# A hybrid attention and state-space block on 8 cores: the stretch from the u products to the gates is rebuilt, with its tables made by VectorE

**Profiler page.** The page is one execution under the profiler, slowest core; times in us unless marked ns, Lnnn a source line. Parts: engine busy times, 40 slices in busy tenths (PEclk is TensorE's granted clock), DMA queues, the critical chain, the costliest instruction groups (busy, mean ns, idle before and its releaser), DMA issues.

```text
span 531.7 us, 9077 instructions; the slowest of 8 cores (526.8 to 531.7 us)
## 1 busy us (share of the span) xinstructions
PE 471.3 (89%) x3553; PEld 445.8 (84%) x3553; DVE 415.8 (78%) x716; ACT 289.1 (54%) x501; POOL 146.4 (28%) x104
## 2 busy tenths in 40 slices
PE   6998839998969999169997999989999999999992
PEld 5776828887869999159996999989999999999991
DVE  3689986899998979984347968999878878854535
ACT  5675517065313575058886466857667657644340
POOL 2334954159999658033000000000000000010002
PEclk9999879999979999779999999999999999999997
DMA  8999316332233345114346445545566556565622
GB/s 234 331 332 319 98 35 162 100 97 69 73 100 95 110 125 186 48 39 120 93 148 229 151 166 171 187 158 159 175 184 195 167 193 181 182 193 185 187 67 79
DMA packets 31298, 81.38 MB, mean 153 GB/s; under 512 B 9048, under 2 KB 12920, under 8 KB 31128
## 3 DMA queue, kind: packets, MB, share of 16 engines
q1 hardware_dynamic: 28240, 79.30, 47.8%
q10 hardware_dynamic: 3016, 1.51, 1.0%
HBM read 77.90 MB, written 1.44 MB: 149 GB/s over the span
## 4 chain that ended last, share of the span: by engine, by line
PE 53%; DVE 32%; DMA 6%; issue 4%; ACT 3%; SPq 1%; DVEq 0%
PE ps L604 16%; PE ps L606 16%; PE ps L605 16%; DVE scanned L1430 4%; DMA stage<-in_xn 3%; DVE h_lo L1363 2%; DMA unit_raw<-in_xpt 2%; DVE power_a L460 1%; DVE powers L463 1%; DVE power_b L461 1%; DVE state_in_blocks L1352 1%; PE ps L713 1%; PE ps L678 1%; ACT stage L830 1%; DVE tmp_a L1327 1%
## 5 line engine op out<-in xcount | busy, mean ns | idle before, releaser
L830 ACT ACTIVATE unit_hi<-unit_raw 128x1024 fp32r<-128x1024 f32 (+1 forms) x121 | 126.5, 1047 | 47.8 <-DMA unit_raw<-in_wu 40.5
L1207 DVE TENSOR_TENSOR unit_lo<-unit_raw,unit_hi 128x1024 fp32r<-128x1024 f32 (+1 forms) x85 | 103.1, 1216 | 37.8 <-ACT unit_hi L830 37.7
L547 POOL TENSOR_TENSOR unit_lo<-unit_raw,unit_hi 128x1024 fp32r<-128x1024 f32 x35 | 87.6, 2511 | 87.5 <-ACT unit_hi L830 86.7
L604 PE MATMUL ps<-h2n_hi,unit_hi 128*128 128x258 f32 x304 | 86.1, 283 | 2.4 <-issue 2.4
L606 PE MATMUL ps<-h2n_hi,unit_lo 128*128 128x258 f32 x304 | 86.0, 283 | 0.0
L605 PE MATMUL ps<-h2n_lo,unit_hi 128*128 128x258 f32 x304 | 85.3, 281 | 0.0
L604 PE MATMUL ps<-h_hi,unit_hi 128*128 128x260 f32 (+2 forms) x224 | 67.2, 300 | 0.0
L593 POOL TENSOR_SCALAR x<-x,params 128x256 f32<-128x256 f32 x3 | 3.2, 1061 | 231.7 <-ACT sq L830 231.7
L606 PE MATMUL ps<-h_hi,unit_lo 128*128 128x260 f32 (+2 forms) x224 | 65.3, 291 | 0.0
L605 PE MATMUL ps<-h_lo,unit_hi 128*128 128x260 f32 (+2 forms) x224 | 65.1, 291 | 0.0
L604 PEld LDWEIGHTS ps<-h2n_hi,unit_hi 128*128 128x128 f32 x304 | 57.2, 188 | 2.7 <-issue 2.6
(11 more groups left out here) (309 smaller groups left out, 1139.5 us busy)
## 6 DMA issues: line engine op xcount, KB each, us to landing
unit_raw<-in_wu SPq DMA_DIRECT2D x106, 512.0 KB, 3.9
stage<-in_xn SPq DMA_DIRECT2D x17, 512.0 KB, 16.1
unit_raw<-in_xpt SPq DMA_DIRECT2D x14, 512.0 KB, 12.0
wu_raw<-in_wu SPq DMA_DIRECT2D x4, 512.0 KB, 8.1
x_ext<-in_xe SPq DMA_DIRECT2D x1, 1536.0 KB, 15.6
x<-in_xe SPq DMA_DIRECT2D x1, 1040.0 KB, 7.7
out<-x ACTq DMA_DIRECT2D x5, 128.0 KB, 2.0
u_steps<-u_feature SPq DMA_DIRECT2D x16, 32.5 KB, 3.0
```

The lines of the kernel that those rows point to most:

```text
L547: nc.gpsimd.tensor_tensor(slot_lo[b][:, :, :], slot_raw[b][:, :, :], f(slot_hi[b][:, :, :]), ALU.subtract).then_inc(unit_ready[b], 1)
L604: mm(out, lh, rh, start=first, stop=False)
L830: return nc.scalar.activation(out, in_, func, **kw)
L1207: tt(slot_lo[b][:, c, :], slot_raw[b][:, c, :], f(slot_hi[b][:, c, :]), ALU.subtract).then_inc(unit_ready[b], 1)
```

**Old kernel.**

- device time, median of 3: 532.7 us (531.47 to 534.55)
- profiled execution: its time, and its span: 533.46 us, 531.7 us
- TensorE matmul busy: 471.3 us (89%)
- VectorE busy: 415.8 us (78%)
- ScalarE busy: 289.1 us (54%)
- GpSimd busy: 146.4 us (28%)
- chain that ended last: TensorE 53%, VectorE 32%, DMA 6%
- low half of a unit on VectorE (line 1207): 1216 ns, 85 times
- low half of a unit on GpSimd (line 547): 2511 ns, 35 times
- 66 to 80 us: TensorE, VectorE busy, granted clock: 5.06 us, 12.57 us, 0.72
- 213 to 226 us: the same: 1.62 us, 12.10 us, 0.73
- 226 to 240 us: the same: 9.12 us, 12.61 us, 0.77
- 188 to 213 us: TensorE, VectorE, GpSimd busy: 25.00 us, 24.16 us, 17.11 us

**Computes.**

```python
h = rms_norm(x, norm_mix); z = h @ w_in              # D = 1024
q, k, v, u, g = split(z)                             # 512 | 128 | 128 | 512 | 2 x 1024
branch_a = window_attention(q, k, v, sinks, bias) @ w_attn_branch
# S5: 32 groups x 64 complex states, 16 channels in each group
a  = exp(lam * dt); bb = (a - 1) / lam * b
h_t = a * h_{t-1} + bb @ u_t                         # over all 2048 frames
y  = gelu(Re(c @ h_t) + d * u); y = y * sigmoid(y @ w_glu + b_glu)
branch_b = y @ w_ssm_branch
x = x + (sigmoid(g_a) * branch_a + sigmoid(g_b) * branch_b) @ w_out
x = x + down(gelu(gate) * val), with val, gate = causal_conv3(rms_norm(x) @ w_up)
return rms_norm(x, norm_final)                       # all in float32
```

**Change tried.** Low halves of units 2 to 9 and of the gates' units from the second gate on go from GpSimd to VectorE; GpSimd keeps those of units 10 to 20 and two clearings. Both tables are made by VectorE ahead of the "v2" sums, in steps of at most 32. The u products leave the banks through ScalarE, and VectorE scales them in one instruction. The items "rr", "tab" and "b2" stand behind products pre 7 and pre 8 in place of u 3, and ScalarE leaves pre 7 to pre 10 in their banks until the v1 items are through. Tile sums go over eight groups at a time in place of four. The 32 scans become two, over a table of rho with zeros at the starts. ScalarE clears three tiles that GpSimd cleared. The polynomial of exp has fused steps.

```diff
-DVE_FROM = PRE + W_A1 - W_K
-DVE_UNITS = {DVE_UNIT} | set(range(DVE_FROM, UNITS))
+DVE_FROM = PRE + W_GATE - W_K + 1
+DVE_EARLY = HALFPRE + 2
+DVE_UNITS = set(range(DVE_UNIT, DVE_EARLY + 1)) | set(range(DVE_FROM, UNITS))
...
-AFTER = {("u", 3): [("rel", 0), ("rr", 0)] + [("tab", i) for i in range(8)] + [("b2", 0)],
-         ("pre", 7): [("v1", i) for i in range(4)], ("pre", 8): [("v1", 4), ("v1", 5)], ("pre", 9): [("v1", 6), ("v1", 7)],
+AFTER = {("u", 3): [("rel", 0)], ("pre", 7): [("rr", 0)] + [("tab", i) for i in range(4)],
+         ("pre", 8): [("tab", i) for i in range(4, 8)] + [("b2", 0)],
+         ("pre", 9): [("v1", i) for i in range(4)], ("pre", 10): [("v1", i) for i in range(4, 8)],
...
-         ("pre", 13): [("v2", 0), ("v2", 1)], ("k", 0): [("v2", 2), ("v2", 3)], ("q", 0): [("v2", 4), ("v2", 5)],
-         ("q", 1): [("v2", 6), ("v2", 7)], ("q", 2): [("st", 0)], ("q", 3): [("st", 1)], ("v", 0): [("st", 2)],
+         ("k", 0): [("v2", 0), ("v2", 1)], ("q", 0): [("v2", 2), ("v2", 3)], ("q", 1): [("v2", 4), ("v2", 5)],
+         ("q", 2): [("v2", 6), ("v2", 7), ("st", 0)], ("q", 3): [("st", 1)], ("v", 0): [("st", 2)],
...
-PHASE_CHUNK = 16
+PHASE_CHUNK = 32
... GpSimd: power_step of ph and pj, xr_lo, and the clearing of wsrc, cpblk and tmat leave it
... ScalarE
+            def zero(flat):
+                return copy(flat, bc(ones[:, 0:1], [P, flat.shape[1]]), scale=0.0)
...
+                if (kind, n) == ("pre", HELD):
+                    wait_side(act, ("v1", 7))
+                    for held in range(HALFPRE, HELD + 1):
+                        pre_out(held)
... VectorE: unit_low(2) to unit_low(8) and xr_lo between its steps up to the powers, then
             own_norm()
+            unit_low(DVE_EARLY)
...
-            for i in range(4):
+            for i in range(0, 8, 2):
                 tile_sums("v1", i)
...
+            table(ph, NST + 1)
+            table(pj, PRE)
+
+            for i in range(0, 8, 2):
                 tile_sums("v2", i)
... in the loop over the "st" items
+                if i:
+                    lows(unit_of("gate", i))
...
-            for a in range(PAIRS):
-                for ri in range(2):
-                    ins = v.tensor_tensor_scan(scan[:, ri, a, :], bc(s["rho"][:, a:a + 1], [P, NST]), rot[:, ri, a, :], gri[:, ri, a:a + 1],
-                                               ALU.mult, ALU.add)
+            order.mark(v.tensor_copy(rho_t[:, :, 1:], bc(s["rho"].unsqueeze(2), [P, PAIRS, NST - 1])))
+            order.mark(v.memset(rho_t[:, :, 0], 0.0))
+            link(tt(gri[:, :, :], gri[:, :, :], bc(s["rho"].unsqueeze(1), [P, 2, PAIRS]), ALU.mult))
+            link(tt(rot[:, :, :, 0], rot[:, :, :, 0], gri[:, :, :], ALU.add))
+            for ri in range(2):
+                ins = v.tensor_tensor_scan(scan[:, ri, :, :].rearrange("p a n -> p (a n)"), rho_t[:, :, :].rearrange("p a n -> p (a n)"),
+                                           rot[:, ri, :, :].rearrange("p a n -> p (a n)"), 0.0, ALU.mult, ALU.add)
...
+            skip()
             for n in range(2 * KD):
-                if n == QK_GATE + 2:
-                    skip()
+                lows(unit_of("gate", n) + LOOK)
```

More of the change, by code:

```diff
@@ L67 @@
 OWN_AT = HALFPRE
+HELD = HALFPRE + 3
 R_GROUPS = ((0, 3), (3, OWN_AT), (OWN_AT, OWN_AT + OWN), (OWN_AT + OWN, PRE + OWN))
@@ L160 @@
 SIDE[("ssq2", 0)], SIDE[("ssq3", 0)] = _n, _n + 1
+assert all(SIDE[(_k, _i)] % 2 == 0 for _k in ("v1", "v2") for _i in range(0, 8, 2))
 U4_UNIT = HALFPRE + SLOTS
@@ L165 @@
 Y_UNIT = PRE + W_GATE - W_K + Y_GATE + SLOTS
-PHASES_UNIT = HALFPRE + 1
-PHASE_CHUNK = 16
+PHASE_CHUNK = 32
 def doubling_steps(end, chunk):
@@ L249, in build @@
         R_S5 = R_U4 + size([PAIRS, NST])
-        ph_a, ph_b = row(R_BB, R_XE, *((n, [2, PAIRS, PHASE_CHUNK], F32) for n in ("phase_a", "phase_b")))
         bbblk, = row(R_BB, R_XE, ("bb_blocks", [PAIRS, 2, PC], F32))
@@ L267, in build @@
         h_hi, tmp_a, tmp_b = row(R_XR, R_W, ("h_hi", [KD, EXT], F32R), ("tmp_a", [2, 4, NST], F32), ("tmp_b", [2, 4, NST], F32))
+        rho_t = at("rho_table", R_XR + size([KD, EXT]), [PAIRS, NST])
         places = [R_TAB + 4 * K * i for i in range(RING0)] + [R_W + 4 * K * i for i in range(RING)] + [R_ROT, R_ROT + 4 * K, R_BB]
@@ L363, in build @@
         angle_ready, sin_ready = sem("angles_ready"), sem("sines_ready")
-        phase1_ready, ph_ready = sem("first_phase_ready"), sem("phases_ready")
-        pow_ready, pj1_ready, pj_ready = sem("powers_ready"), sem("first_tile_power_ready"), sem("tile_powers_ready")
+        pow_ready = sem("powers_ready")
         bb_ready = sem("bb_ready")
@@ L505, in _ @@
                     if j == 0:
-                        sp.wait_ge(u_ready, KS)
+                        sp.wait_ge(u_ready, 1)
                         sp.wait_ge(nat_st, 16)
@@ L549, in _ @@
             tt = nc.gpsimd.tensor_tensor
[L550 to L555, removed]
             for u in range(UNITS):
                 low(u)
[L558 to L580, removed]
+                if u == DVE_EARLY + 1:
+                    pool.wait_ge(pre_sq, STAGES)
+                    nc.gpsimd.memset(bbblk[:, :, :, :], 0.0).then_inc(bz, 1)
                 if u == PRE + 2:
@@ L583, in _ @@
                     nc.gpsimd.memset(qT[:, 0, :, 0:CH - HALO], 0.0).then_inc(qz, 1)
[L584 to L587, removed]
             for m in range(POOL_OUT):
@@ L660, in small @@
                     for g in range(4):
-                        ins = mm(ps[:, b, g * HALFPRE * SC:(g + 1) * HALFPRE * SC].rearrange("p (j c) -> p j c", c=SC),
+                        ins = mm(ps[:, b, g * P:g * P + HALFPRE * SC].rearrange("p (j c) -> p j c", c=SC),
                                  tab[:, 4 * i + g, :, :].rearrange("p r s -> p (r s)"), utok[:, :, (4 * i + g) * SC:(4 * i + g + 1) * SC],
@@ L975, in gelu, with pre_out @@
                 copy(zc[c % 4][1][:, :], zc[c % 4][1][:, :], ACT.Gelu_apprx_tanh).then_inc(gelu_ready, 1)
+            def pre_out(n):
+                g = NUMBER[("pre", n)]
+                wait_product(act, g)
+                col = n if n < OWN_AT else n + OWN
+                act.wait_ge(pre_r, 1 + [lo <= col < hi for lo, hi in R_GROUPS].index(True))
+                copy(utok[:, n % HALFPRE, :], ps[:, bank_of(g), :], scale=rpre[:, col:col + 1]).then_inc(bank_free[bank_of(g)], 1)
             def table_ahead(func):
@@ L1007, in _ @@
                     if n == 0:
-                        pre_root(2)
                         pre_squares(PRE)
+                    wait_product(act, g)
+                    copy(uT[:, n, :, :].rearrange("p t n -> p n t"), ps[:, b, 0:M].rearrange("p (n t) -> p n t", t=STEP)).then_inc(free, 1)
                 elif kind == "pre":
+                    if n == 3:
+                        act.wait_ge(xe_in, 16)
+                        copy(xr_hi[:, :, :], xe[:, :, LEAD:]).then_inc(xr_half, 1)
                     if n < len(SQUARED):
@@ L1013, in _ @@
                     if n == 2:
+                        high(ahead)
                         act.wait_ge(angle_ready, 1)
@@ L1018, in _ @@
                         pre_root(1)
[L1019 to L1029, removed]
+                    if n < HALFPRE or n > HELD:
+                        pre_out(n)
                     high(ahead)
                     if n == HALFPRE + 2:
+                        act.wait_ge(pool_set, 1)
+                        wait_side(act, ("tab", 7))
+                        zero(wsrc[:, :, :, :, :, :].rearrange("p a k t g c -> p (a k t g c)")).then_inc(wz, 1)
                         act.wait_ge(xn_ready, 1)
@@ L1048, in _ @@
                     act.sem_inc(vt_ready, 1)
+                    wait_side(act, ("v2", 7))
+                    zero(cpblk[:, :, :, :, :, :].rearrange("p r a l g c -> p (r a l g c)")).then_inc(cz, 1)
+                    zero(tmat[:, :, :].rearrange("p a n -> p (a n)")).then_inc(tz, 1)
                     act.wait_ge(bz, 1)
@@ L1134, in _ @@
                     small(item)
+                if (kind, n) == ("u", KS - 1):
+                    pre_root(2)
+                if (kind, n) == ("pre", HALFPRE + 1):
+                    pre_squares(PRE + OWN)
+                    pre_root(3)
+                if (kind, n) == ("pre", HELD):
+                    wait_side(act, ("v1", 7))
+                    for held in range(HALFPRE, HELD + 1):
+                        pre_out(held)
         @block.vector
@@ L1152, in exp_of @@
                 link(stt(r, k, -1.4286068203094172e-06, r, ALU.mult, ALU.add))
[L1153 to L1158, removed]
+                order.mark(ts(e2[:, :], k, 127.0, 8388608.0, ALU.add, ALU.mult))
+                link(ts(e, r, 1.0 / 5040, None, ALU.mult))
+                for c in (1.0 / 720, 1.0 / 120, 1.0 / 24, 1.0 / 6, 0.5, 1.0):
+                    link(stt(e, e, c, r, ALU.add, ALU.mult))
+                link(stt(out, e, 1.0, e2[:, :].bitcast(F32), ALU.add, ALU.mult))
```

(54 more changed lines are left out.)

**Forecast.** VectorE was taken to set the pace up to 240 us, with TensorE's 29 us of waits the most to win. With 41 us added against 44 removed, shorter waits and a steadier clock were to give 516 us (506 to 529).

**After the run.** Change in run time: +0.63%.

The changed kernel takes 536.42 us (median of 7 runs, 534.92 to 570.25) beside 532.36 us before (7 runs, 531.47 to 534.55). The ratio is 1.0063, with a 95% interval of 1.004 to 1.0086: slower by 0.6%, where 516 us were forecast. The run of 570.25 us is one in which the cores of one die had a granted clock of 0.81 to 0.84 in place of some 0.95; all ratios here leave such runs out.

The account below looks back on a forecast made before the run.

Parts of the forecast that it names:

- The tables fill VectorE's waits for TensorE, some 8 us.: Ahead of and within the v2 sums: VectorE's waits there, some 8 us, were to be filled by making both tables.
- The logits should come some 12 to 15 us earlier.: At the attention: with VectorE's waits filled, its first logits were to come some 12 to 15 us earlier.
- The waits that were forecast to go: TensorE's waits: 8.9 us for the "rr" diagonals and 4.0 for xr's low half go; 4.9 at the attention shrinks by 3.
- The tables at "about 14 us": Work added to VectorE: both tables, worked out from 1225 ns for 1024 elements and less for short steps, about 14 us.
- Ten low halves ahead of the logits as a cost of 12 us: Work added to VectorE ahead of the first logits: ten low halves at 1.2 us, within 22 us that include eight early ones.
- So 16 us go: Work removed from VectorE: 32 scans of 22.8 us become two of some 5 us plus a table of 1.5 us.
- The steadier clock adds a little.: The clock falls near TensorE's gaps, so fewer gaps were to give a small further gain, with no size given.
- The strongest way to the other side: Tables and ten low halves ahead of the scan, gates starve, stretching stays: 540 us; slower by over 0.5% had chance 0.08.

**Why the prediction was wrong.**

It forecast 516 us (506 to 529) for a kernel that took 532.4 us before, and 536.4 us were measured. The main cause: VectorE computes the phase and tile-power tables in its own order right where TensorE needs it. They hold it for 20.0 us, TensorE waits 15.9 us for a bank that VectorE has yet to free, and nothing covers it. The bank is needed for the "v2" items, the state sums of the earlier tiles. With the tables' computation left out and all else as changed, the kernel took 518.6 us; with the tables on GpSimd, 520.1 us. So something near the forecast came about only with the tables off VectorE.

- **"The tables fill VectorE's waits for TensorE, some 8 us."** This is the step that failed: there was nothing to fill. On the slowest core before the change VectorE idled 0.2 us ahead of its v2 sums and never within them, then 1.2 us at the state items and 2.6 us at the start-state item. It was TensorE that waited at the v2 items, 4.1 us. In the changed kernel with the tables' computation left out, VectorE did not wait for TensorE at the place of the tables or within the v2 sums either. So the tables cost their whole length: without them the first product of branch a came 17.3 us earlier, which is about their 20.0 us less the 2.7 us in which VectorE then clears them. Putting them behind the v2 sums, where they took 14.0 us, covered them no better: TensorE waited 9.3 us at a state item, and the kernel took 529.9 us. From 25 us to its first logits VectorE did less work than before (170.5 beside 178.7 us on core 1), but it idled 29.1 us there beside 15.1: the two engines took turns. Its longest wait, 6.7 us for transposes that TensorE could only make after waiting 10.1 us for VectorE, stands ahead of the output states and so ahead of the tables in program order, where they cannot fill it.
- **"The logits should come some 12 to 15 us earlier."** They came 3.4 us later: 223.9 us in the mean of eight cores beside 220.5 before. With the tables' computation left out they came at 206.6 us, 13.9 us earlier than before, which is what was forecast with the tables made. The sum was made at that one point. VectorE's balance up to the logits says when TensorE's wait there ends, but the change also altered the earlier points where TensorE needs VectorE, and each became a wait of its own: 10.1 us at the transposes of the blocks, 15.9 us at the v2 items, 7.2 us at gate 5.
- **The waits that were forecast to go did go**: the one for the diagonals (8.9 us), the one for the low half of xr (4.0), and both at the logits (11.4 and 4.9, of which the second was forecast only to shrink by 3). This part was right, and in the kernel with its tables on GpSimd, which is 2.4% faster than the one before, these four waits are gone too.
- **The tables at "about 14 us"** was the right size for their own work: 14.0 us when they run while GpSimd is idle. Where the change puts them, they meet three low halves of GpSimd and take 20.0 us. The forecast priced them from products that ran alone and did not ask what GpSimd does in that stretch. Even the 14.0 us cost the kernel some 11 us: with the tables behind the v2 sums it took 529.9 us beside the 518.6 us of the kernel that only clears them in 2.7 us.
- **Ten low halves ahead of the logits as a cost of 12 us** was the wrong way round in its effect. With the gates' low halves back on GpSimd, the kernel took 544.4 us, 8 us more, since they then run beside VectorE's state products and stretch these from 0.4 to 0.7 us to 2.5 to 2.9 us.
- **"So 16 us go" for the scans.** The two scans took 4.54 us as forecast (5 us), but the 12 us of excess in the old ones belonged to the meeting with GpSimd, not to the scans, and no run shows it gone while GpSimd makes its low halves in that stretch. With the two scans alone put into the kernel before, they took 8.80 us, the instructions behind them were stretched, and 2.5 us were won.
- **"The steadier clock adds a little."** It did not come. The mean granted clock from 25 to 226 us was 0.91 after and 0.92 before on core 1. From 164 to 170 us, right behind the wait of 15.9 us, it was 0.53, near the lower of TensorE's two levels (1.2 of 2.4 GHz), and two v2 items took 3.73 us there beside 1.93 us ahead of the wait.
- **The strongest way to the other side** named the tables in VectorE's order and gave 540 us, close to what came, but it counted gates starving for low halves beside them. That wait was 7.2 us and stood unchanged in the kernel without tables. With the gates' low halves on GpSimd it fell to 3.8 us, but other waits grew. No run removed it alone, so its worth is open. The forecast gave this whole direction a chance of 0.08.

The wait of 10.1 us for the blocks was looked at too. Building the blocks ahead of the last four v1 sums left the time where it was (4.4 us over the kernel before, beside 4.1), because TensorE then waits for the banks of those sums.

**What to carry to other kernels.**

Where two engines feed each other in fixed orders, make the sum at every point where one hands over to the other, and not at the last one: work moved into an order costs its full length if it stands ahead of a hand-over for which the other engine has nothing else left to do. Before moving work off a slow engine, look whether that engine's work was on any path: with these tables on GpSimd the kernel took 520.1 us, with them on VectorE 536.4 us. Read the waits at a hand-over in both directions before counting on idle time there. And when an instruction looks slow, compare its shortest execution with its mean; if the excess comes from a neighbour engine, merging instructions passes the excess on to the next ones, and moving the neighbour's work away is what removed it here.

**What the runs showed of the hardware.**

In the changed kernel three of VectorE's products stood still for most of the GpSimd product that they met, whatever their own size: 32 elements took 2.00 us instead of 0.22, 128 took 2.40 instead of 0.30, 512 took 2.83 instead of 0.68, each time with a GpSimd low half of 2.4 to 3.2 us at the same moment. The Trainium skill, page "SBUF — State Buffer", section "SBUF: two separate sides", says that the port pair which VectorE and GpSimd share is an exclusive lock held for a whole instruction and not a split of bandwidth. The added 1.8 to 2.2 us, nearly independent of the size, agree.

The loss goes both ways: low halves on GpSimd took 2.4 us alone, and 3.15 and 3.47 us where VectorE's long products ran. It also depends on the operands. The products of the tile sums, which read a bank and one tile of SBUF, and the reductions behind them, which read one tile, kept their times of some 1.08 us while GpSimd made low halves beside them. In the kernel with the tables behind the v2 sums, these sums ran from 142.26 to 159.3 us with two low halves at 145.48 and 150.14. VectorE's timeline of it and then GpSimd's:

```profile
145.26 1.07 DVE L1330 TENSOR_REDUCE sum_im<-t_b 128x56 f32<-128x896 f32 x1
146.36 1.09 DVE L1324 TENSOR_TENSOR t_a<-ps,b_re 128x896 f32<-128x896 f32 x1
```

```profile
145.48 2.39 POOL L549 TENSOR_TENSOR unit_lo<-unit_raw,unit_hi 128x1024 fp32r<-128x1024 f32 x1 [1.17 <-ACT unit_hi L802]
150.14 2.40 POOL L549 TENSOR_TENSOR unit_lo<-unit_raw,unit_hi 128x1024 fp32r<-128x1024 f32 x1 [2.27 <-ACT unit_hi L802]
```

The scans over 1040 elements took 2.31 us each without a meeting, where a product of 1024 elements takes 1.22 us. The Trainium skill, page "DVE: opcode table, instruction layouts, handler registers and perf-mode slots", section "Datapath and trigger behaviour", says that the built-in scan runs at half throughput. The trace agrees, with a factor of 1.9.
